# Attention output projection by token group, FFN operands made ahead of their use, the last down projection by halves

## What was changed

1. The attention output is split into high and low parts by token group (`ON[g]`), and the output projection runs as 16 slots: the 8 weight tiles for group 0, then the same 8 again for group 1, each slot two halves of 384 tokens. Weights are loaded and split twice.
2. Group 0's sum of squares, its norm and its seven operands are made while group 1's eight slots run (`j` from 8 to 15). Three operands are finished inside the first FFN step.
3. Group 1's squares and norm are made in the first steps of group 0 (`side`). Its seven operands are made tile by tile beside group 0's down projections 2 to 9 (`stage_part`, `stage_hi`), written to DRAM by GpSimd's queue (`XD`), and read back into `XH`/`XL` as each of them is used for the last time by group 0.
4. Group 0's final squares, norm and output are made one piece at a time beside group 1's pairs; its output is stored there.
5. The last down projection goes over one half of the tokens, then over the other, through six PSUM banks. The first half's final norm and output are made beside the second; the last one or three squares go straight into the sum on TensorE. GpSimd's two output tiles are the last two and no longer the first two.
6. The loops over pairs of steps are written out on all engines.

```diff
-          ("wo", 8, 3), ("q", 8, 3), ("xo", 8, 3)]
+          ("wo", 8, 3), ("q", 8, 3), ("xo", 16, 2)]
...
+STAGED = (T1, B11, T3, B22, T2, B21, T4)
...
+    XD = nc.dram_tensor("scratch_XD", (7, 2, P, HT, HB), F32).ap()
...
+        def x_load(j):
+            sp.wait_ge(S("products"), 7 * (G_STEPS - 1) + j + 1)
+            sp.dma_start(XH[j][:].bitcast(F32), XD[j, 0]).then_inc(S(f"xop_in{j}"), 16)
+            sp.dma_start(XL[j][:].bitcast(F32), XD[j, 1]).then_inc(S(f"xop_in{j}"), 16)
...
@@ gpsimd
+        for a in range(HT):
+            for m, op in enumerate(STAGED):
+                f = (2, 0, 1, 3, 4, 0, 2)[m]
+                pool.wait_ge(S("staged_lo"), 7 * a + m + 1)
+                pool.dma_start(XD[op, 0, :, a], SH[m % 3][:].bitcast(F32)).then_inc(S(f"staged_out{m}"), 16)
+                pool.dma_start(XD[op, 1, :, a], SL[f][:].bitcast(F32)).then_inc(S(f"staged_out{m}"), 16)
@@ tensor
-        slots("xo", 4, K8, xin)
-        sums(2, ACC2)
+        for j in range(XO_SLOTS):
+            g = j // KT
+            pe.wait_ge(wlo, SLOT0["xo"] + j + 1)
+            for b in range(2):
...
+                for k in range(KT):
+                    last = product(xo_bank(j, b), wts(j % 2, k), (ON[g][:, 0, k, acol(b)], ON[g][:, 1, k, acol(b)]),
+                                   k == 0, k == KT - 1)
+                last.then_inc(res, 1)
+            if j == KT:
+                pe.wait_ge(S("squares_added"), 2 * KT)
+                group_sums(0, FA)
...
+        def last_down(n, p, d):
             for b in range(2):
+                for m in range(4):
...
+                    for e in range(2):
...
+                        for k in range(2):
+                            pe.wait_ge(S("act_lo"), 4 * d + 2 * k + b + 1)
+                            last = product(PS[2 + (idx + 2) % RING][:, 0:HB], factors((p + m) % RINGF, 2 * e + k),
+                                           (AF[:, 0, k, acol(b)], AF[:, 1, k, acol(b)]), k == 0, k == 1)
+                        last.then_inc(S("down_made"), 1)
+                    if b and m == 0:
+                        last_sums(0, 1)
+            last_sums(1, 3)
...
-            with nc.tensor.Fori(1, CHUNKS - 2) as i:
+            for i in range(CHUNKS - 1):
                 pair(i)
...
@@ vector
+        def stage_part(a, slot):
+            if slot == 0:
+                stored(a - 1, 5)
+                stored(a - 1, 2)
+                stage_tile(0, a, 0)
+                stage_tile(1, a, 1)
...      (eight such slots, one after each m of a down projection: 4 tiles normed, 4 mixed, 7 low parts,
...       all 128x384; ScalarE makes 7 high parts in `stage_hi`)
+        for j in range(XO_SLOTS):
+            if j + 1 < XO_SLOTS:
+                lo(SLOT0["xo"] + j + 1)
...
+            if j == 9:
+                for b in range(2):
+                    reciprocal(0, b, gcol(0, b), sums_bank(b), UP1)
+            if j == 10:
+                normed(XF[B11], 0, 0)
+                normed(XT4, 0, 1)
...      (the other operands and the first weight entries in j = 11 to 15)
             for b in range(2):
+                dve.wait_ge(res, RES0["xo"] + 2 * j + b + 1)
+                h = HR[:, j % KT, gcol(j // KT, b)]
+                V.tensor_tensor(h, xo_bank(j, b), h, ALU.add).then_inc(evac, 1)
...
-            if g == 0:
-                ng, nu, n2 = r + G_RAWS, r + G_RAWS + 1, n + G_ENTRIES
-                normed(1, B11, 0, 0).then_inc(S("x_made"), 1)
...      (all seven operands of group 1, made here before)
+        for k in range(KT):
+            last_add(0, k)
+            if k:
+                final_add(0, k - 1)
+        for k in range(KT):
+            last_add(1, k)
+            if 0 < k <= 5:
+                final_add(1, k - 1)
+            if k == 4:
+                reciprocal(3, 0, gcol(1, 0), PS[0], UP1)
+            if k > 4:
+                y_last(0, 2 * (k - 5))
+                y_last(0, 2 * (k - 5) + 1)
+        reciprocal(3, 1, gcol(1, 1), PS[1], UP1)
+        for k in range(KT - POOL_TILES):
+            y_last(1, k)
```

More of the change, by code:

```diff
@@ L518, in _, with xo_weights @@
                 load_memory(h)
-        with loop(nc.sync, 3) as i:
-            for par in range(2):
-                weights(SLOT0["xo"] + par + 2, par, i)
+        def xo_weights(j):
+            sp.wait_ge(wlo, SLOT0["xo"] + j - 1)
+            sp.dma_start(WR[:, j % 2, :], io["W_all"][SLOT0["xo"] + j % KT]).then_inc(raw[j % 2], 16)
         def raw_load(r, slot, used):
@@ new lines, in _ @@
+            raw_load(r + G_RAWS - 2, FFN_W + G_RAWS - 2, n + G_ENTRIES - 11)
+            raw_load(r + G_RAWS - 1, FFN_W + G_RAWS - 1, n + G_ENTRIES - 8)
+            if g == 0:
+                raw_load(r + G_RAWS, FFN_W, n + G_ENTRIES - 5)
+                for m in range(7):
+                    sp.wait_ge(S(f"staged_out{m}"), 32 * HT)
+                x_load(0)
+                x_load(1)
+                raw_load(r + G_RAWS + 1, FFN_W + 1, n + G_ENTRIES - 2)
+                x_load(2)
+                x_load(3)
+                raw_load(r + G_RAWS + 2, FFN_W + 2, n + G_ENTRIES)
+                x_load(4)
+                x_load(5)
+                x_load(6)
@@ L1295, in _ @@
                 act.wait_ge(S("att_out"), 2 * n + e + 1)
-                copy(XN[:, 0, 2 * h + e, blk(b)], PS[6 + e][:]).then_inc(S("o_hi"), 1)
-        residual("xo", 2)
-        square(2, KT - 1, RES0["xo"] + NB * KT, SQ2[:, 1, :])
+                for g, c0, c1, s0 in OPIECES[b]:
+                    last = copy(ON[g][:, 0, 2 * h + e, c0:c1], PS[6 + e][:, s0:s0 + c1 - c0])
+                last.then_inc(S("o_hi"), 1)
         def entry_hi(n, p, src):
@@ L1334, in ffn_step @@
                 if j == 2:
-                    if not (isinstance(s, int) and s == 0):
+                    if s == 0:
+                        act.wait_ge(S("x_ready"), 5)
+                    else:
                         act.wait_ge(S("acts"), 2 * s - 1)
@@ L1390, in _, with staged_hi @@
-        norm_root(0)
-        norm_root(1)
-        act.wait_ge(res, RES0["ffn"])
[L1393 to L1399, removed]
+                if side and m in (0, 2):
+                    side_square(side[0], side[1] + m // 2)
+                if stage is not None:
+                    stage_hi(stage // 2, 4 * (stage % 2) + m)
+        def staged_hi(a, m, f, made):
+            act.wait_ge(S("staged_made"), 8 * a + made)
+            if m >= 3:
+                act.wait_ge(S(f"staged_out{m - 3}"), 32 * (a + 1))
+            elif a:
+                act.wait_ge(S(f"staged_out{(6, 4, 5)[m]}"), 32 * a)
+            copy(SH[m % 3][:], SF[f][:]).then_inc(S("staged_hi"), 1)
@@ new lines, in stage_hi, with x_hi @@
+        def stage_hi(a, slot):
+            if slot == 2:
+                staged_hi(a, 0, 2, 3)
+                staged_hi(a, 1, 0, 1)
+            if slot == 3:
+                staged_hi(a, 2, 1, 5)
+            if slot == 4:
+                staged_hi(a, 3, 3, 4)
+            if slot == 5:
+                staged_hi(a, 4, 4, 6)
+                staged_hi(a, 5, 0, 7)
+            if slot == 6:
+                staged_hi(a, 6, 2, 8)
+        def x_hi(j):
+            act.wait_ge(S("x_made"), (1, 6, 7, 5, 3, 8, 4)[j])
+            copy(XH[j][:], (XF[0], XF[1], XF[2], XF[3], XT1, XT4, XB22)[j][:]).then_inc(S("x_high"), 1)
@@ new lines, in side_square @@
+        def side_square(g, k):
+            if g and k == 0:
+                for m in range(7):
+                    act.wait_ge(S(f"staged_out{m}"), 32 * HT)
+            if g == 0 and k == 0:
+                act.wait_ge(S("x_ready"), 7)
+            if g:
+                act.wait_ge(S("down_added"), 16 * (CHUNKS - 1) + 2 * (k + 1))
+            if KT * g + k:
+                act.wait_ge(S("side_added"), KT * g + k)
+            nc.scalar.activation(FS[:], HR[:, k, (1 - g) * GRP:(2 - g) * GRP], ACT.Square).then_inc(S("side_squares"), 1)
@@ L1422, in pair @@
                 else:
                     ffn_step(n + PAIR0 + 11 + 18 * i, 1, s + 3 + 2 * i, 1, q + 4, q + 5, "D", q + 6,
[L1424 to L1431, removed]
+                             q + 8 if g == 0 else None, q + 9, 0)
+            for i in range(CHUNKS - 1):
+                pair(i, last=i == CHUNKS - 2)
@@ L1943, in _ @@
                 dve.wait_ge(S("o_hi"), 2 * n + e + 1)
-                V.tensor_tensor(XN[:, 1, 2 * h + e, blk(b)], PS[6 + e][:], XN[:, 0, 2 * h + e, blk(b)].bitcast(F32),
-                                ALU.subtract).then_inc(S("o_lo"), 1)
+                for g, c0, c1, s0 in OPIECES[b]:
+                    last = rest(ON[g][:, 1, 2 * h + e, c0:c1], PS[6 + e][:, s0:s0 + c1 - c0],
+                                ON[g][:, 0, 2 * h + e, c0:c1])
+                last.then_inc(S("o_lo"), 1)
             if n + 2 < HEADS * NB:
                 probs(n + 2)
-        then(V.memset(ACC2[:], 0.0))
-        def xo_pair(i):
-            for par in range(2):
-                j = 2 * i + par
```

(145 more changed lines are left out.)

392 lines of the change are left out of this document (186 added, 206 removed).

## The program it belongs to

```python
def memory_cross_attention(hn, mem, ...):
    ...
    o = jnp.einsum("bhlm,bmhd->blhd", p, v).reshape(bsz, L, D_MODEL)
    return o @ w_xo
def swiglu(hn, w_gate_up, w_down):
    gate, up = jnp.split(hn @ w_gate_up, 2, axis=-1)
    return (jax.nn.silu(gate) * up) @ w_down
def trunk(...):
    ...
    h = h + memory_cross_attention(rmsnorm(h, norm_xattn_g[l]), mem, ...)
    hn = rmsnorm(h, norm_ffn_g[l])
    h = h + swiglu(hn, w_gate_up[l], w_down[l])   # D_FF = 2816
    return rmsnorm(h, norm_final_g)
```

## Baseline

| | us |
|---|---|
| median of 3 runs | 2645.53 |
| lowest, highest | 2643.18, 2646.0 |
| the profiled execution's own time | 2648.44 |
| its span in the profile | 2646.7 |
| TensorE busy (matmuls) | 2483.9 (94%) |
| VectorE busy | 1627.5 (61%) |
| ScalarE busy | 750.0 (28%) |
| GpSimd busy | 278.9 (11%) |
| mean granted TensorE clock | 0.973 |

### One profiled run, no edit

How to read it: one execution, slowest core, us unless ns; L and a number is a source line. 1 busy time by engine, 2 the same in 40 slices (tenths; PEclk the granted TensorE clock), 3 DMA queues, 4 the chain that set the end, 5 groups by cost and what they waited for, 6 DMA issues and landing times.

```text
span 2646.7 us, 36239 instructions
## 1 busy us (share of the span) xinstructions
PE 2483.9 (94%) x12340; PEld 2193.4 (83%) x12340; DVE 1627.5 (61%) x2900; ACT 750.0 (28%) x1168; POOL 278.9 (11%) x236
## 2 busy tenths in 40 slices
PE   6899999799999999999999779999999799999986
PEld 5688887678889788888768579999999799999986
DVE  6634553368880784352543487777777967777777
ACT  5201110322221431220431142333323432333322
POOL 3178870000000220000000000000000000000000
PEclk9999999999999999999999889999999899999998
DMA  5332227532226542232311012221212121121222
GB/s 198 124 116 98 85 74 155 148 118 79 79 79 170 196 174 92 75 108 79 92 48 56 0 56 64 71 65 62 74 61 72 38 66 64 64 71 63 71 63 96
DMA packets 97896, 236.08 MB, mean 89 GB/s; under 512 B 13728, under 2 KB 47008, under 8 KB 97824
## 3 DMA queue, kind: packets, MB, share of 16 engines
q1 hardware_dynamic: 94464, 223.61, 26.3%
q0 software_dynamic: 3360, 11.54, 1.4%
HBM read 183.24 MB, written 53.97 MB: 90 GB/s over the span
## 4 chain that ended last, share of the span: by engine, by line
PE 80%; DVE 11%; issue 4%; ACT 2%; DMA 2%; POOL 1%; SPq 1%; DVEq 0%; POOLq 0%; ACTq 0%
PE bank L687 25%; PE bank L689 24%; PE bank L688 24%; PE bank L964 2%; PE bank L910 1%; PE bank L941 1%; ACT EH L1060 1%; DVE EL L1973 1%; DVE UP L2011 1%; DMA BBL<-scratch_BB 1%; POOL ACC L586 1%; DVE AF L1481 1%; DVE XL L2079 1%; DVE SW L1982 1%; DVE XF L2067 1%
## 5 line engine op out<-in xcount | busy, mean ns | idle before, releaser
L687 PE MATMUL bank<-XN,WLO 128*128 128x512 f32 x1344 | 524.6, 390 | 3.1 <-DVE XN L1944 1.7
L688 PE MATMUL bank<-XN,WHI 128*128 128x512 f32 x1344 | 523.6, 390 | 0.0
L689 PE MATMUL bank<-XN,WHI 128*128 128x512 f32 x1344 | 523.6, 390 | 0.0
L687 PE MATMUL bank<-XH,EL 128*128 128x384 f32 x1232 | 422.3, 343 | 50.0 <-DVE UP L2004 18.7
L688 PE MATMUL bank<-XL,EH 128*128 128x384 f32 x1232 | 417.2, 339 | 0.0
L689 PE MATMUL bank<-XH,EH 128*128 128x384 f32 x1232 | 417.1, 339 | 0.0
L687 PEld LDWEIGHTS bank<-XN,WLO 128*128 128x128 f32 x1344 | 252.4, 188 | 56.8 <-issue 4.7
L688 PEld LDWEIGHTS bank<-XN,WHI 128*128 128x128 f32 x1344 | 252.4, 188 | 52.8 <-issue 0.5
L689 PEld LDWEIGHTS bank<-XN,WHI 128*128 128x128 f32 x1344 | 252.4, 188 | 52.3
L687 PEld LDWEIGHTS bank<-XH,EL 128*128 128x128 f32 x1232 | 234.7, 191 | 63.1 <-issue 39.2
L687 PE MATMUL bank<-AF,EL 128*128 128x384 f32 x704 | 240.0, 341 | 20.3 <-DVE HR L2055 15.8
(11 more groups left out here) (232 smaller groups left out, 3576.2 us busy)
## 6 DMA issues: line engine op xcount, KB each, us to landing
RAW<-W_all SPq DMA_DIRECT2D x132, 512.0 KB, 3.5
WR<-W_all SPq DMA_DIRECT2D x84, 512.0 KB, 4.6
scratch_G<-GS SPq DMA_DIRECT2D x16, 768.0 KB, 3.8
XS<-xT SPq DMA_DIRECT2D x8, 768.0 KB, 4.8
scratch_CO<-COS SPq DMA_DIRECT2D x8, 768.0 KB, 4.1
COL<-scratch_CO SPq DMA_DIRECT2D x8, 768.0 KB, 4.3
G2L<-scratch_G SPq DMA_DIRECT2D x8, 768.0 KB, 5.8
G1L<-scratch_G SPq DMA_DIRECT2D x8, 768.0 KB, 7.2
```

The source lines that it names most:

```text
L687: pe_mm(out, w[1], x[0], start=first, stop=False, skip_group_check=onto)
L688: pe_mm(out, w[0], x[1], start=False, stop=False, skip_group_check=onto)
L689: return pe_mm(out, w[0], x[0], start=False, stop=last, skip_group_check=onto)
```

## Expected

The prediction took TensorE to bound the kernel from output projection through FFN, except at three seams. Its terms, -37 + 3 - 13 + 6 - 12 = -53 us, gave 2592 us, range 2578 to 2610.

## Measured

New time over old: 0.9898, so faster.

The changed kernel took 2618.03 us (median of 4 runs, 2614.88 to 2620.59) against 2644.36 us for the kernel before on the same chip (median of 4, 2640.8 to 2646.0). The ratio is 0.9898, 95% interval 0.9884 to 0.9911: 1.0% or 26 us faster, half of what was forecast. The profiled execution took 2616.12 us, its span is 2614.4 us.

A forecast was written before the change was run, and what follows sets the result against it.

The forecast's parts named there:

- First seam: Output projection (xo) to FFN: 42 us lost before, 5 us left for three late operands, so -37 us.
- the 3 us for narrower matmuls: Output projection: 576 matmuls of 512 columns become 768 of 384, costing about +3 us.
- the two rates: TensorE's matmuls per us before the change: 5.61 in the steady FFN, 4.43 in the output projection.
- Second seam: Group 0 to group 1: 21 us lost before, 8 left for late operands and squares now elsewhere, so -13 us.
- Staging: Down projections: 15 added VectorE operations per round, some 4 us per down projection, partly delaying TensorE: +6 us.
- Nearly full: VectorE inside a down projection before the change: 16 adds in 17 us, taken as leaving little room for staging.
- The end: From the last down projection on: only one half's finishing work remains, with VectorE lagging some 3 us: -12 us.
- The strongest way to slower: Round through DRAM: if 11 MB return only at 69 GB/s, 160 us, kernel ends at about 2711 us; slower given 0.03.

## Looking back

### Why the forecast had the right sign and twice the size

The forecast was 53 us faster (2592 us, at most 2610). Measured were 26 us (2618 us). The kernel is faster because TensorE no longer stands between the output projection and the FFN (35.5 us less there), and gained only half of what was forecast mainly because TensorE now stands 9.4 us behind a norm in each of the two groups. Step by step:

- **First seam, projection to FFN: forecast 42 us lost before, 5 left, 3 more for 384-column matmuls, so -34; the traces show -35.5 from the projection's first matmul to the first step's copy. Right.** Before, TensorE waited at this seam while VectorE and ScalarE made operands, and ran part of it at half clock (0.77 in the mean over 80 us). With only the making of the operands put back behind the projection the kernel took 2641.7 us, 23.6 us more. This is the main cause of the gain: VectorE had the time beside the projection (63 of 120 us busy now, 33 before). One part was luck: the 3 us for narrower matmuls do not follow from the two rates it named (576 matmuls at 4.43 per us are 130 us, 768 at 5.61 are 137, so 7 us). The projection took 3.9 us longer, 134.7 against 130.8, because its 768 matmuls ran at 5.9 per us and not at the FFN's 5.61.
- **Second seam, group to group, with the squares and norms now elsewhere: forecast 21 us lost before, 8 left, so -13. This is the step that failed.** At the place itself the sum came out: 12.6 us less from the last step of group 0 to the first of group 1. That the 40.2 us there are still 8.4 above an ordinary interval, the 8 us foreseen, is luck, for TensorE waits for no reloaded operand: 3.7 us of it are weights that queue behind the reloads (with that load issued first TensorE's wait fell from 6.83 to 3.49 us and the kernel took 2609.7 us), and the rest is that wait of 3.49 us, which the kernel before had too, with about 2 us at half clock behind it. But the norms that were moved came back as a new stop. Each group now has a norm of the other group in its first steps, and TensorE stands 9.4 us behind it, since the down projection reuses the banks of the sums and the roots and reciprocals come last on their engines; then some 2 us at half clock. Group 0's first steps grew by 16.9 us, where the kernel before had no such norm, and group 1's by 4.6 us, although two of the intervals there fell by 7.0 and 2.8 us as work left them. All of this second seam therefore cost 9 us (16.9 + 4.6 - 12.6) where -13 was forecast. That is a miss of 22 us, the largest by far: the end adds 10, and the rest came out 11 us better than forecast (2.5 of them the earlier start of the projection, which no term had), which makes the 21 us between the forecast's 53 and the traces' 32. The forecast had put squares and late operands together at 8 us, and did not read which banks the sums use and who writes them next. With roots and reciprocals moved into the step, nothing else changed, the wait fell to 3.4 us, with the half clock behind it still there, and the kernel took 2598.4 us, 19.6 us less and inside the range that was forecast; 14 us of this lie at the two norms in the traces. So this is the main cause of what was missing.
- **Staging beside the down projections: forecast +6 us; +3.4 us in 15 intervals. Right in kind, too high.** 15 operations of 384 columns per round, half of them for each down projection, cost TensorE 0.5 us there. "Nearly full" was too strong a reading of 16 adds in 17 us: at 555 ns they are 9 us, and with all else VectorE was busy 13.1 of the 16.8 us of a down projection before, and is 15.9 of 17.5 us now; more is idle in the step beside it.
- **Group 0's output: not in the sum.** Before, eight products in a row before the last down projection but one held TensorE up by some 9 us (41.5 us for the last interval against 32.3 now); spread out they cost 0.9 us per interval. With them left out the interval is 31.4 us again and the kernel took 2606.8 us. Net -3.2 us.
- **The end: forecast -12 us; -1.9 us in the trace, and with the old end put back alone the kernel took 2618.8 us, 0.8 us more. Mis-sized.** What follows TensorE's last product of the down projection shrank by 5.6 us, from 24.4 to 18.8, and not by 12: VectorE's last add ends 6.2 us behind TensorE where 3 us of lag were foreseen. And the last down projection grew from 18.1 us to 20.3 (sums between its products, a longer first wait), and to 21.8 in this profile, where a stretch at half clock falls in it. The adds, squares' sums, reciprocals and products are still VectorE's, only earlier, and are more than fits beside 8 us of TensorE's second half. With six products left out there the lag was 3.4 us and the kernel took 2613.6 us; at the place itself that is 2.3 us, and the difference of the medians is not clear of the noise.
- **The strongest way to slower, a reload at 69 GB/s, did not come about.** From 1973 to 2053 us the core moved 222 GB/s, and from 2022 to 2042, beside the reloads, 418 to 424 GB/s with the DMA engines busy throughout, where the FFN had used 60 to 70: what a stretch moves can be what it asks for, and not a bound. A reload of 768 KB took 13 to 14 us in the middle there and not 4.3, as many were under way at once.

One term of the norm's cost can be set beside a page. The Trainium skill gives a table load on ScalarE as about 1.28 us, and about 1.38 us of drain with it ("ScalarE: Activation LUTs", What ACT_TABLE_LOAD costs). The trace has the load at 1.28 us, but no drain: the root starts 0.01 us after the load ends, at 1606.66 us, and the activation before had ended 0.02 us ahead of the load. The measurement decides: 1.28 us.

What stays open: the medians of three of the kernels run (roots and reciprocals inside the step, the weights first, group 0's output products left out) lie 4 to 6 us below what their intervals at the edit account for. The spans of their profiled executions do so by 3.2 and 3.6 us in the first two and not at all in the third. Of this, 1.6 us are the stretch at half clock in the changed kernel's last down projection, and the rest is where the output projection starts, at 1363.5 to 1369.4 us in kernels that are the same up to there. Why that varies was not looked into. Nor was it tried to give the sums two banks that the next down projection does not write, or to let that projection begin with its two free banks.

### What to carry to other kernels

When work is moved beside a busy TensorE, look past its duration at what TensorE does next in the same PSUM banks: here a short chain (sum, table load, root, reciprocals) that stood last in the queues of its engines was paid in full as 9.4 us of waiting, and as 3.4 us once it was moved in among the step's own work. Make one mark that occurs once per step (here a copy behind the first product) and compare the kernels interval by interval; totals hid gains of 57 us and losses of 25. And splitting the last stage in halves gains much only if the engine that finishes the output has time for the first half while the second is computed.

### What was not expected of the hardware

- After 9.4 us without a matmul TensorE's granted clock was 0.66 in the mean over the next 5 us (20 matmuls in place of about 30), and after a wait of 3.4 us (roots and reciprocals inside the step) it was 0.67: the shorter wait did not save the half-clock stretch. After the wait of 1.88 us in the last down projection the mean was 0.66 in two of the six profiles that have it and full in the other four: the same program text can show 1.6 us more or less there.
- Loops written out cost no time that shows: 31.4 us per interval with and without, though the instruction queue q8 moved 1.25 MB in place of 0.69 MB.
- A weight load of 512 KB behind reloads of 768 KB took 9.1 us to land in place of 3.5 us. The mean over 80 us shows the DMA engines only 57% busy; over the 10 us from 2022 they were full, at 418 GB/s.
